# A third buffer for modulation weights, `w_in` in three pieces, and PE transposes evacuated by ACT for the first norm of every tile

## The edit

- `ada` weights get a third buffer, `stage2`, in the memory of `w_out`. The parts use the buffers 0, 1, 2, 0, 1, 0; `w_out` is loaded later, by POOL within tile 0 and once part 2 is used, and part 5 is loaded at the end of POOL's tile 0.
- `w_in` is loaded in three pieces of four columns of 128, in the order 0, 4, 1, 5 | 2, 6, 3, 7 | 8 to 11, and `shift_in` and its eviction are split alike. The second `shift_in` follows gates(0, 0), the third gates(0, 2). The loads of tile 1's rows wait for the first `Q`, and the next ones for the first `P`.
- Part 2 runs between the turns of tile 1 and Q(1, 0), part 3 behind Q(1, 1), parts 4 and 5 ahead of W(0, 0); parts 2, 3 and 5 change their PSUM banks, and DVE evicts 2, 4 and 5 earlier.
- Tiles 2 to 4 are turned as 0 and 1 were: `T` on PE between W(k - 1, 1) and W(k - 1, 2), `evT` on ACT between the second square of W and `mult`. The DMA transposes of the first norm go; those of the second norm stay.

```diff
...
@@ -162,9 +157,10 @@
         hb2 = at("hb2", 208736, [128, 2, 1024], BF16)
 
         stage = at("stage", 7936, [128, 2, 8, 1024], BF16)
+        stage2 = at("stage2", 68160, [128, 8, 1024], BF16)
         bada = at("bada", 40960, [12, 512])
         g2row = at("g2row", 208736, [128, 1024])
-        identb = at("identb", 4288, [128, 128], BF16)
+        identb = at("identb", 139648, [128, 128], BF16)
         silu = at("silu", 2080, [128, 8, 17], BF16)
         sel = at("sel", 2368, [12, 12, 17])
         onerow = at("onerow", 3200, [17, 128])
...
@@ -322,7 +317,20 @@
         WIDE = {0: 0, 2: 1, 3: 2}
 
         def ada_bank(pi):
-            return {1: 4, 3: 6, 4: 4, 5: 4}.get(pi, 0)
+            return {1: 4, 2: 6, 4: 4}.get(pi, 0)
+
+
+        ADA_SLOT = (0, 1, 2, 0, 1, 0)
+
+        def ada_slot(pi):
+            return (stage2[:] if ADA_SLOT[pi] == 2 else stage[:, ADA_SLOT[pi]]), d_ada[ADA_SLOT[pi]], 16 * ADA_SLOT[:pi + 1].count(ADA_SLOT[pi])
+
+        def win_at(c):
+
+            return 2 * (c % 4) + c // 4 if c < 8 else c
+
+        def bin_bank(b):
+            return b % 2
 
         def row_of(pi):
 
@@ -376,19 +384,20 @@
 
                 lo = ada_bank(pi)
                 need(a_silu, 1)
-                need(d_ada[pi % 2], 16 * (pi // 2 + 1))
+                wada, done, cnt = ada_slot(pi)
+                need(done, cnt)
                 if pi == 2:
+                    need(a_th, 4)
+                elif pi == 3:
                     need(a_T, 8)
-                elif pi == 3:
-                    need(a_th, 4)
                 elif pi == 4:
                     need(a_P, 8)
                 elif pi == 5:
-                    need(v_ada, 5)
+                    need(a_Z, 4)
                 if pi in (1, 4):
                     for c in range(8):
                         for k in range(8):
-                            ins = pe.matmul(ps[:, lo, c * 17:(c + 1) * 17], lhsT=stage[:, pi % 2, k, c * 128:(c + 1) * 128], rhs=silu[:, k, :],
+                            ins = pe.matmul(ps[:, lo, c * 17:(c + 1) * 17], lhsT=wada[:, k, c * 128:(c + 1) * 128], rhs=silu[:, k, :],
                                             start=(k == 0), stop=(k == 7))
                     ins.then_inc(p_ada, 1)
                     return
...
@@ -405,15 +414,18 @@
 
                 need(v_ada, 2)
                 need(d_win[b], 16)
-                for c in ((0, 1, 2, 3, 4, 5, 6, 7), (8, 9, 10, 11))[b]:
+                need(a_T, 4)
+                if b == 2:
+                    need(v_bin, 1)
+                for c in range(4):
                     for k in range(8):
-                        ins = pe.matmul(ps[:, 6 + b, (c % 8) * 17:(c % 8 + 1) * 17], lhsT=w_in_sb[:, c, k, :], rhs=shT[:, k, :], start=(k == 0), stop=(k == 7))
+                        ins = pe.matmul(ps[:, bin_bank(b), c * 17:(c + 1) * 17], lhsT=w_in_sb[:, 4 * b + c, k, :], rhs=shT[:, k, :], start=(k == 0), stop=(k == 7))
                 ins.then_inc(p_bin, 1)
 
             def bcast(pi):
 
                 need(v_oh, 1)
-                need(v_ada, pi + 1)
+                need(v_ada, {0: 1, 2: 4, 3: 4}[pi])
                 need(a_bc, WIDE[pi])
                 for half in range(2):
                     ins = pe.matmul(ps[:, half, :], lhsT=onerow[:, :], rhs=row_of(pi)[:, half * 512:(half + 1) * 512], start=True, stop=True)
@@ -423,15 +435,21 @@
 
                 need(a_id, 1)
                 need(a_bc, 1)
+                if k >= 2:
+                    need(a_Z, 4 * (k - 1))
+                if k == 2:
+                    need(v_ada, 6)
                 pe.wait_ge(v_n1, sub(k, i) + 1)
                 need(a_T, sub(k, i) - 1)
+                if k == 1:
+                    need(v_bin, 3)
                 for c in range(8):
                     ins = pe.transpose(out=turn_bank(i)[:, c * 128:(c + 1) * 128], in_=hb[:, i, c * 128:(c + 1) * 128], identity=identb[:])
                 ins.then_inc(p_T, 1)
 
             def P(k, g):
                 N = seqs(k)[0]
-                need(d_win[1], 16)
+                need(d_win[2], 16)
                 need(a_gg, 4 * k + 3 + g // 2)
                 for kk in range(8):
                     ins = pe.matmul(ps[:, 2 + g, 0:N], lhsT=w_in_sb[:, 8 + g, kk, :], rhs=hT[:, kk, 0:N], start=(kk == 0), stop=(kk == 7))
@@ -439,13 +457,9 @@
 
             def Q(k, q):
                 N = seqs(k)[0]
-                need(d_win[0], 16)
+                need(d_win[q // 2], 16)
                 if q < 2:
-                    for i in range(nsub(k)):
-                        if k < 2:
-                            need(a_T, 4 * k + 4)
-                        else:
-                            need(d_t1[i], turned1(k, i))
+                    need(a_T, 4 * k + nsub(k))
                     if k >= 2:
                         need(v_rw, sub(k - 2, 1 + q) + 1)
                     need(a_P, 4 * (k - 1) + (2, 4)[q])
...
@@ -494,7 +507,11 @@
                     need(a_th, 4 * (k + 1) + 4)
                 elif i < 3:
                     need(a_P, 4 * (k + 1) + 2 * i)
+                else:
+                    need(a_T, min(4 * (k + 3), NS))
                 if k == 0 and i == 2:
+                    need(v_ada, 5)
+                if k == 0 and i == 3:
                     need(v_ada, 6)
                 for half in range(2):
                     for kk in range(8):
@@ -570,9 +587,10 @@
             shift_in(0)
             Q(0, 0)
             Q(0, 1)
-            shift_in(1)
             for k in range(NT):
                 gates(k, 0)
+                if k == 0:
+                    shift_in(1)
                 if k == 1:
                     bcast(2)
                 Q(k, 2)
@@ -581,7 +599,9 @@
                     bcast(3)
                 Q(k, 3)
                 gates(k, 2)
-                if k >= 1:
+                if k == 0:
+                    shift_in(2)
+                else:
                     Z(k - 1, 0)
                 P(k, 0)
                 P(k, 1)
@@ -596,16 +616,19 @@
                 if k == 0:
                     for i in range(4):
                         T(1, i)
+                    ada(2)
                     Q(1, 0)
                     Q(1, 1)
-                    ada(2)
                     ada(3)
                     continue
-                W(k - 1, 0)
-                W(k - 1, 1)
                 if k == 1:
                     ada(4)
                     ada(5)
+                W(k - 1, 0)
+                W(k - 1, 1)
+                if k < NPT:
+                    for i in range(nsub(k + 1)):
+                        T(k + 1, i)
                 W(k - 1, 2)
                 W(k - 1, 3)
                 if k < NPT:
...
@@ -812,10 +835,10 @@
 
             act.dma_start(out=bada[:], in_=bada_d).then_inc(d_bada, 16)
             act.dma_start(out=sel[:].rearrange("p a b -> p (a b)"), in_=sel_d).then_inc(d_sel, 16)
+            act.dma_start(out=xn[:, 1, :], in_=src_x(0, 1)).then_inc(d_xn[1], 16)
+            act.dma_start(out=x0b[:, 1, :], in_=src_x(0, 3)).then_inc(d_x0[1], 16)
             for r, pi in enumerate((0, 2, 3, 5)):
                 act.dma_start(out=row_of(pi), in_=gvec_d[r:r + 1, :].to_broadcast([17, D])).then_inc(d_gb[r], 16)
-            act.dma_start(out=xn[:, 1, :], in_=src_x(0, 1)).then_inc(d_xn[1], 16)
-            act.dma_start(out=x0b[:, 1, :], in_=src_x(0, 3)).then_inc(d_x0[1], 16)
             def resF_last():
 
                 i = NS - 1
@@ -897,6 +920,9 @@
                     continue
                 sqW(k - 1, 1)
                 rstdW(k - 1, 1, 1)
+                if k < NPT:
+                    for i in range(nsub(k + 1)):
+                        evT(k + 1, i)
                 mult(k, 0)
                 mult(k, 1)
                 sqW(k - 1, 2)
@@ -980,15 +1006,20 @@
             def ev_bin(b):
 
                 v.wait_ge(p_bin, b + 1)
-                if b == 1:
-                    v.tensor_copy(out=bF[:, 8:12, :], in_=ps[:, 7, 0:68].rearrange("p (c s) -> p c s", c=4)).then_inc(v_bin, 1)
-                    return
-                c = ch.inc(v.tensor_copy(out=bF[:, 0:8, :], in_=ps[:, 6, 0:136].rearrange("p (c s) -> p c s", c=8)))
+                src = ps[:, bin_bank(b), 0:68]
+                if b == 2:
+                    v.tensor_copy(out=bF[:, 8:12, :], in_=src.rearrange("p (c s) -> p c s", c=4)).then_inc(v_bin, 1)
+                    return
+                need(d_vecs, 16)
+                src = src.rearrange("p (q h s) -> p h q s", q=2, h=2)
+                ch.inc(v.tensor_copy(out=bF[:, 2 * b:2 * b + 2, :], in_=src[:, 0]))
+                c = ch.inc(v.tensor_copy(out=bF[:, 4 + 2 * b:6 + 2 * b, :], in_=src[:, 1]))
                 v.wait_ge(v_ch, c)
                 taps = vecs[:, V_CONV:V_CONV + 24].rearrange("p (q k) -> p q k", k=6)
-                c = ch.inc(v.tensor_tensor(out=dvec[:, 24:28], in0=bF[:, 0:4, 0], in1=taps[:, :, 3], op=ALU.mult))
+                d = dvec[:, 24 + 2 * b:26 + 2 * b]
```

(78 more changed lines are left out.)

## What the kernel has to compute

```python
mod = einsum('bd,de->be', silu(c), w_ada) + b_ada          # 6 parts of 1024
sh1, sc1, ga1, sh2, sc2, ga2 = split(mod, 6)
h  = rms(x, g_pre1) * (1 + sc1) + sh1
u  = h @ w_in                                              # 1024 -> 512 xb, 512 gb, 512 pb
xc = causal_dwconv(xb, conv_buf, w_conv, b_conv)           # 4 taps
r, i = sigmoid(xc @ w_a + b_a), sigmoid(xc @ w_i + b_i)    # per head of 64
log_a = -8 * r * softplus(-lam);  a = exp(log_a)
hr = scan(a, sqrt(-expm1(2 * log_a)) * i * xc)             # h_t = a_t h_(t-1) + b_t
lru = hr * gelu(gb)
pz = (multiscale_pool(pb) @ w_pool) * pool_scale           # causal means over 2, 4, 8, 16 rows
x  = x + ga1 * rms(concat(lru, pz) @ w_out, g_post1)
h2 = rms(x, g_pre2) * (1 + sc2) + sh2
up = causal_dwconv(h2 @ w_up, ffn_buf, w_fconv, b_fconv)   # 1024 -> 2 * 2816, 3 taps
x  = x + ga2 * rms((gelu(up[:2816]) * up[2816:]) @ w_down, g_post2)
```

## Baseline

| | before |
|---|---|
| time, median of 3 runs (lowest, highest) | 913.04 us (912.25, 913.35) |
| the profiled execution | 914.52 us, span 913.0 us on the slowest core |
| spans of the cores | 906.5 to 913.0 us |
| busy: PE, DVE, ACT, POOL | 746.7, 556.5, 449.9, 297.7 us |
| chain that ended last: PE, DVE, DMA, issue, ACT, POOL | 70%, 6%, 6%, 6%, 5%, 3% |

### Its profile

How to read it: one execution, slowest core, us unless ns; L and a number is a source line. 1 busy time by engine, 2 the same in 40 slices (tenths; PEclk the granted TensorE clock), 3 DMA queues, 4 the chain that set the end, 5 groups by cost and what they waited for, 6 DMA issues and landing times.

```text
span 913.0 us, 12916 instructions; the slowest of 8 cores (906.5 to 913.0 us)
## 1 busy us (share of the span) xinstructions
PE 746.7 (82%) x3716; PEld 346.9 (38%) x3716; DVE 556.5 (61%) x821; ACT 449.9 (49%) x846; POOL 297.7 (33%) x350
## 2 busy tenths in 40 slices
PE   0249576857896954857999999999999999999996
PEld 0024222313332324323454545445454544444443
DVE  0023684537789687558888888888888862223222
ACT  1134762726784754447666666666666642111111
POOL 1011294181366294413343434343433330000000
PEclk9967787969876865779999999999999999999998
DMA  9999808823772534476962121212121235443431
GB/s 182 179 196 201 157 8 147 131 75 96 185 168 90 127 92 100 117 154 149 164 109 47 24 47 24 47 24 47 24 47 24 47 60 182 115 116 94 131 100 70
DMA packets 58230, 93.53 MB, mean 102 GB/s; under 512 B 29584, under 2 KB 38172, under 8 KB 57392
## 3 DMA queue, kind: packets, MB, share of 16 engines
q0 software_dynamic: 10544, 35.52, 24.1%
q1 hardware_dynamic: 47064, 55.56, 22.6%
q10 hardware_dynamic: 552, 1.62, 0.6%
HBM read 101.87 MB, written 19.53 MB: 133 GB/s over the span
## 4 chain that ended last, share of the span: by engine, by line
PE 70%; DVE 6%; DMA 6%; issue 6%; ACT 5%; POOL 3%; another core or an unknown queue 1%; SPq 0%; DVEq 0%; ACTq 0%; POOLq 0%
PE ps L538 35%; PE ps L561 17%; PE ps L456 5%; DMA sb_stage<-w_ada 4%; PE ps L501 3%; PE ps L437 3%; PE ps L400 2%; DMA x1scr<-sb_xh 2%; POOL sb_pAB L1314 1%; PE ps L398 1%; PE ps L552 1%; PE ps L470 1%; DVE sb_rt L1114 1%; ACT sb_junk L654 1%
## 5 line engine op out<-in xcount | busy, mean ns | idle before, releaser
L538 PE MATMUL ps<-sb_h2raw,sb_wu 128*128 128x512 bf16 (+1 forms) x1760 | 335.3, 352 | 6.3 <-DVE sb_acc L1163 3.2
L538 PEld LDWEIGHTS ps<-sb_h2raw,sb_wu 128*128 128x128 bf16 x1760 | 165.8, 97 | 175.2 <-issue 9.4
L1385 POOL TENSOR_TENSOR sb_fT<-sb_acc 128x510 bf16<-128x510 f32 (+1 forms) x110 | 122.5, 1113 | 222.6 <-ACT sb_acc L803 173.7
L799 ACT ACTIVATE sb_acc<-ps,sb_beff,sb_vecs 128x510 f32<-128x510 f32 x176 | 133.9, 777 | 76.1 <-PE ps L538 75.4
L1159 DVE SCALAR_TENSOR_TENSOR sb_acc<-ps,sb_vecs,sb_acc 128x510 f32<-128x510 f32 (+1 forms) x220 | 143.1, 668 | 46.4 <-ACT sb_acc L799 46.4
L1163 DVE SCALAR_TENSOR_TENSOR sb_acc<-ps,sb_vecs,sb_acc 128x510 f32<-128x510 f32 (+1 forms) x220 | 136.5, 663 | 0.1
L561 PE MATMUL ps<-sb_wdA,sb_fT 128*128 128x512 bf16 x576 | 126.9, 379 | 0.0
L456 PE MATMUL ps<-sb_hT,sb_w_in_sb 128*128 128x512 bf16 (+1 forms) x320 | 78.6, 416 | 21.0 <-DVE sb_rt L1114 15.7
L1175 DVE SCALAR_TENSOR_TENSOR sb_rt<-ps,sb_stats,sb_G 128x1024 f32<-128x1024 f32 x16 | 20.5, 1284 | 110.6 <-ACT sb_stats L635 110.6
L561 PEld LDWEIGHTS ps<-sb_wdA,sb_fT 128*128 128x128 bf16 x576 | 56.4, 98 | 68.0
L501 PE MATMUL ps<-sb_w_out_sb,sb_mixT 128*128 128x512 bf16 x272 | 71.4, 431 | 11.0 <-ACT sb_mixT L756 9.5
(11 more groups left out here) (155 smaller groups left out, 811.8 us busy)
## 6 DMA issues: line engine op xcount, KB each, us to landing
sb_stage<-w_ada POOLq DMA_DIRECT2D x6, 2048.0 KB, 44.3
sb_wu<-w_up POOLq DMA_DIRECT2D x22, 512.0 KB, 6.3
sb_x1l<-x1scr SPq DMA_DIRECT2D x17, 512.0 KB, 5.2
yp<-sb_x1l SPq DMA_DIRECT2D x16, 512.0 KB, 3.9
sb_xn<-xp SPq DMA_DIRECT2D x11, 512.0 KB, 12.4
sb_wdA<-w_down POOLq DMA_DIRECT2D x1, 4608.0 KB, 33.3
sb_xr<-xp SPq DMA_DIRECT2D x8, 512.0 KB, 7.0
x1scr<-sb_xr SPq DMA_DIRECT2D x8, 512.0 KB, 4.7
```

The costliest lines, as they stand in the source:

```text
L538: ins = pe.matmul(ps[:, 2 * (n % 4) + h, 0:N], lhsT=wu[:, j % 4, kk, h, :], rhs=h2T[:, kk, c0:c0 + N], start=(kk == 0), stop=(kk == 7))
L799: act.activation(out=u_acc(n, h), in_=u_ps(n, h, 0), func=AF.Identity, scale=v_ffn(h, j, 2), bias=bias).then_inc(a_acc, 1)
L1385: g.tensor_tensor(out=fT[:, j, c0:c0 + N], in0=acc[:, n % 3, 0, 0:N], in1=acc[:, n % 3, 1, 0:N], op=ALU.mult).then_inc(g_f, 1)
```

## On the chip

The edit saved 0.73% of the run time.

| | before | after |
|---|---|---|
| time, median (lowest, highest) | 913.19 us (912.25, 913.46) | 906.54 us (904.02, 908.17) |
| ratio | | 0.9927, 95% interval 0.9901 to 0.9952 |
| the profiled execution | 914.52 us, span 913.0 us | 904.02 us, span 902.4 us |
| spans of the cores | 906.5 to 913.0 us | 894.0 to 902.4 us |

The changed kernel is 0.73% (6.65 us) faster; its range holds no time of before. The profiled execution of after is the shortest of its four, that of before is 1.3 us above its median. All ratios are of executions in which no die as a whole was held back; the medians given for the experiments are over all executions, which moves them by 0.6 us at most.

The account below looks back on a forecast made before the run. Ahead of the up-projections no engine's total binds; PE, DVE, ACT and POOL hand tiles on, so only the wait ending last counts. Terms -8 (start) - 4 (tile 1) + 5 (tiles 2 and 3) = -7 us of 913.0: 906 us, 896 to 913.

Parts of the forecast that it names:

- Start: Before the first gates: shorter waits for `w_in` (6.6 us) and biases (2.0 us) save about 8 us.
- the gates' own wait of 2.0 us for the biases: At the first gates: this wait goes too, so the gates come 8 us earlier, Q(0,0) some 6 us.
- no rows load beside the weight: At the start: keeping next-tile row loads away from the first `w_in` piece helps bring Q(0,0) some 6 us earlier.
- Tile 1: DVE's 11.0 us wait before the sixth modulation part, less 5.5 us W(0,0) slip and 3.9 us evictions: 4 us counted saved.
- the 3.9 us charged for the evictions: Tile 1: four new ACT evictions, 0.96 us each, add 3.9 us ahead of `mult`.
- the 2.4 us that the sum added for W(0, 2) and W(0, 3): Tile 1: W(0,2) and W(0,3) done earlier than before raise the saving from 1.6 to 4 us.
- Tiles 2 and 3: ACT evictions ahead of `mult` cost 3.9 us in tile 2 and 1 us in tile 3; 5 us lost in the sum.
- DVE's remaining work was taken as fixed: Tile 2: DVE works from `mult` to the convolution's end with hardly a pause, so evictions cost 3.9 us.
- The other side: Sixth part's weights, behind `w_out`, land late, holding W(0,0) 12 us or more: about 917 us; chance of slower 0.12.

## Review

### Why the prediction was right, and where its terms were off

The time was forecast at 906 us, 896 to 913, and came out at 906.54 us. The main cause is as forecast: PE no longer waits 6.6 us for `w_in` before its first projection, and DVE no longer stands 11.0 us before the last modulation part in tile 1. With the old start put back the kernel took 0.82% (7.5 us) more, with the two late parts put back 0.60% (5.5 us) more; with the turns by DMA put back it took 0.43% (3.9 us) less. But the three terms of the sum were each off, the sum has no term for TensorE's clock, which moved tile 1 by about 2 us, and the agreement to half a microsecond is partly luck.

- **Start, forecast at 8 us.** It brought about 6. To the first gates it is 9.4 us (26.1 to 16.7 us after the second modulation part's matmuls), but to the second gates only 7.1 us (30.0 to 22.9), the turns of tile 1 start 5.9 us earlier (51.4 to 45.5 us), and the first gates of tile 1 6.4 us earlier (88.4 to 82.0 us). The step that failed was to add the gates' own wait of 2.0 us for the biases to the 6.6 us of the weight: PE got to its first gates sooner, but the next step followed the first projection, which moved by 6.0 us. At the second gates PE waits for POOL's cast, which waits for DVE's convolution (core 3):

```profile
76.97 0.59 PE L483 MATMUL ps<-sb_xcb,sb_wg_sb 128*128 128x512 bf16 x2 [1.35 <-POOL sb_xcb L1383]
```

  The reason given beside it, that no rows load beside the weight, was wrong as well: with the row loads early again, the bias matmuls `shift_in` started 7.3 us after that part instead of 7.2. With the first piece at 2 MB again they waited 7.2 us for it, so it is the smaller first piece.
- **Tile 1, forecast at 4 us.** It brought 6.5 us (78.7 to 72.2 us). W(0, 0) slipped by 5.5 us as counted (28.1 to 33.6 us after the first gates of the tile), and DVE's idle time of 11.0 us went. But about 2 of the 6.5 us go with the clock, for which the sum has no term. In the first 39 us of the tile all eight cores of the kernel before were granted 1.2 GHz for 10.6 to 12.2 us; after the change six had 6.9 to 7.6 us of it and took 71.7 to 72.2 us, one had 14.0 us and took 75.4, one had 18.5 us and took 77.5: half a us of tile for each us at 1.2 GHz. An estimate from that leaves about 4.4 us at a like clock. The clock is in DVE's wait as well: the last part's matmuls took 10.7 us before, at 1.2 GHz, and 5.6 us after, at 2.4 GHz (core 3). One half of them, without its bias row, before and after:

```profile
195.84 3.58 PE L400 MATMUL ps<-sb_stage,sb_silu 128*17 128x512 bf16 x8
...
165.04 1.90 PE L409 MATMUL ps<-sb_stage,sb_silu 128*17 128x512 bf16 x8
```

  So the 4 us are near what the edit did, but by two errors that cancel. The step that failed was the 3.9 us charged for the evictions: DVE's next products do wait 7.71 us instead of 3.58, but with the turns back on DMA cores at a like clock took only 1.2 to 1.7 us less (70.7 to 71.1 us instead of 71.7 to 72.2). Without that overcharge 11.0 less 5.5 less about 1.3 already gives 4.2, and no row shows the 2.4 us that the sum added for W(0, 2) and W(0, 3). POOL, which casts for the next gates, is nearly as late as DVE in this tile: with the evictions its cast waited only 1.85 us for DVE's convolution (core 3), so their end could have given no more than that.
- **Tiles 2 and 3, forecast to lose 5 us.** Against the kernel before they lost 1.0 us and nothing; against the same kernel turned by DMA tile 2 lost 1.6 us, and a loss in tile 3 is not shown. The price was taken from the right row: ACT's four evictions took 3.86 us and DVE waited 3.98 us instead of 0.43. What failed was that DVE's remaining work was taken as fixed. It shrank from 24.2 to 22.4 us. The likely reason, argued from the overlap, is that it now lay more behind POOL's pooling than beside it: the four products of `mix` took 2.48 us instead of 4.83 to 4.85.
- **The other side**, the last part's weights landing after PE wants them: it did not come. PE had no wait for them; the only one for modulation weights behind the first part was 2.0 us, for the second (core 3).

What stays open is the spread from core to core. By the distances, the way from the second modulation part to the end fell by 9.7 us on the median core (853.1 to 843.4 us), and the span of the profiled executions by 10.6 us, but the time by 6.65 us. The three shares measured one by one, 7.5 and 5.5 less 3.9, make 9.1 us and are nearer to the distances. Most of that difference is which executions were profiled: that of before was 1.3 us above its median (914.52 us), that of after 2.5 us below (904.02 us). The changed kernel's times lie further apart (904.02 to 908.17 us, before 912.25 to 913.46 us), and the profile after suggests why. The time is that of the slowest core, and now the cores part in tile 1: 71.7 to 72.2 us on six, 75.4 and 77.5 us on cores 6 and 1. These two were granted a lower TensorE clock there. Stretch 140 to 180 us of the changed kernel on cores 1 and 3, with the granted clock as the third value from the end (a mean over its two levels, 1.2 and 2.4 GHz; 1.0 is 2.4 GHz throughout):

```profile
140.00:180.00 40.00, 37.99 (x184) 14.00 (x183) 14.28 (x19) 18.66 (x30) 3.86 (x10) 0.80 0.42 78
...
140.00:180.00 40.00, 35.96 (x211) 15.47 (x210) 16.73 (x21) 24.58 (x42) 7.81 (x13) 0.94 0.48 101
```

Core 6, which was granted 0.83 in this stretch and whose second part began 3.9 us later than on the median core (57.7 against 53.8 us), set the time. In the kernel before, every core stood at 0.83 there. Core 1 took longest from its second part to the end (847.6 us), but had begun at 53.4 us. Ahead of the stretch PE had been idle on core 6 as on core 3, 11.4 and 11.3 us before `gates(1, 0)`, so that idle time doesn't tell them apart. In the four profiles with the two parts early, 12 of 32 cores had 13 us or more at 1.2 GHz in those first 39 us and the others 8.1 us or less; in the two with the parts late all 16 had 10.2 to 12.2 us. So the place of the parts goes with the clock, and what makes one core fall and another not was not tried.

### What to carry to other kernels

A wait that ends on one engine is worth what the next engine in the hand-over gains, so measure a start by the first thing that depends on it downstream (here 6 us, not the 9 us that PE itself shows). Matmuls whose eviction another engine must run in order can belong ahead of the work that this engine has to do, even if they delay PE: here 5.5 us on PE ended a wait of 11 us on DVE. Before an extra 4 us on one engine is charged in full, look whether the work it pushes back has been running beside another engine that slows it. And before a difference of a few microseconds is put down to an edit, compare cores that were granted the same clock: here cores of one kernel lay up to 5.8 us apart in one tile, with the clock.

### What was not expected of the hardware

DVE's product of two operands in SBUF, four times 128x512, took 2.48 us when POOL was idle for most of the time and 4.83 to 4.85 us beside POOL's additions over 128x524. The Trainium skill, in SBUF — State Buffer, section "Who interferes with whom", says that a DVE instruction with two inputs in SBUF contends with a GpSimd instruction that reads SBUF; the two durations agree with it. No run took POOL's work away by itself, so the cause is argued from the overlap.

Two row loads of 512 KB that ACT issues at the start landed far earlier when they stood ahead of the four loads of norm weights and not behind them. The DMA issues before, the last number in us from issue to landing (slowest core, to 200 us):

```profile
sb_xn<-xp ACTq DMA_DIRECT2D x1, 512.0 KB, 38.4
sb_x0b<-xp ACTq DMA_DIRECT2D x1, 512.0 KB, 40.0
```

and after (slowest core, to 220 us):

```profile
sb_xn<-xp ACTq DMA_DIRECT2D x1, 512.0 KB, 10.1
sb_x0b<-xp ACTq DMA_DIRECT2D x1, 512.0 KB, 14.1
```

It is not seen to move the time, as the first norm waits for the first modulation part. With the rows of tile 1 loaded at once again the two still took 10.2 and 14.2 us, and with `w_in` in two pieces besides 8.4 and 12.7 us (core 3), so neither of these is the reason. That the order alone did it was not tried.

The same start differs by some microseconds from chip to chip and from run to run: the second part's matmuls began at 54 us (median of the cores) on the first chip after the change, at 56 us before it, and at 57.5 to 59 us in the four experiments, on the other chip.
